# All three depthwise convolutions of a decoder layer on sixteen 32x32 squares of TensorE's array

## The diff under test

The array is used as sixteen squares of 32x32. Four chunks of 128 channels are convolved together: for one tap, sixteen matmuls, each with a 32x32 diagonal (32 partitions by 32 columns), in four turns of four. In each turn the four matmuls use four different row strips and four different column strips of the array and write four different banks. Since row strip i always writes bank i, the channels of the weights' columns are permuted on the host (a swap of 32-channel groups among four chunks) so that bank i comes out as the true chunk i; the returned histories are permuted back. The number of matmuls for one tap of four chunks goes from 4 to 16. The diagonals have 32 columns: those of the 31-tap and 4-tap convolutions are built once for the whole kernel, those of the feed-forward once for each of its 11 groups in each block. The 4-tap convolution runs on four chunks at a time, behind projections 4, 8 and 12, with six input buffers that lie in the tile mixT instead of two of its own; the 31-tap one runs in one pass for each column stretch; the feed-forward's runs on four chunks at a time. Beside the delta rule the feed-forward now has banks 0 to 4, the delta rule banks 5 to 7, and the delta rule's first unit of work is split in two steps.

```diff
+TILE = 32
+SIDE = 128 // TILE
+SLOTS = 6
...
-    return {"z": 32, "glu": 64, "cconv": 32, "ln": 48}.get(u[0], 4)
+    return {"z": 32, "glu": 64, "cconv": 90, "ln": 48}.get(u[0], 4)
+
+
+def passes(b):
+
+    return 2 if BLOCKS[b][1] else len(rngs(b))
...
+    conv = {2 + 4 * p: [("cconv", b, p)] for p in range(passes(b))} if b else {}
...
-        if 0 < c < 13:
-            yield ("qconv", b, c - 1)
-        for u in conv[c * 4 // 3:(c + 1) * 4 // 3]:
+        if c in (4, 8, 12):
+            yield ("qconv", b, c // 4 - 1)
+        for u in conv.get(c, ()):
             yield u
-        if 2 < c < 11:
-            yield ("sq", b, c - 3)
+        if 4 < c < 13:
...
-            yield [("decay", b, t), ("kq", b, t)] + ([("osq", b, t - 1)] if t else [])
+            yield [("decay", b, t)]
+            yield [("kq", b, t)] + ([("osq", b, t - 1)] if t else [])
...
+            if i and q == 0:
+                out.append((4 * nt, [("fconv", b, i - 1)] + ([("upout", b, i - 1)] if ns else [])))
+    out.append((4 * nt, [("fconv", b, 10)] + ([("upout", b, 10)] if ns or b == LASTP else [])))
...
-RINGS = {"all": range(8), "dense": range(4), "delta": range(4, 8)}
+RINGS = {"all": range(8), "dense": range(5), "delta": range(5, 8)}
...
-    qbp = [sb("qbp%d" % i, [128, 3 + 640], BF16) for i in range(2)]
-    qbs = [uniS[:, 4416 + i * 176:4592 + i * 176] for i in range(2)]
+    qbp = [mixT[:].rearrange("p k n -> p (k n)")[:, i * 643:(i + 1) * 643] for i in range(SLOTS)]
+    qbs = [uniS[:, 1408 + i * 176:1584 + i * 176] for i in range(SLOTS)]
...
-    dgc = [sb("dgc%d" % i, [128, 8, 128], BF16) for i in range(2)]
-    dgq = [sb("dgq%d" % i, [128, 4, 128], BF16) for i in range(2)]
-    dgf = [sb("dgf%d" % i, [128, 4, 3, 128], BF16) for i in range(2)]
+    dgc = sb("dgc", [128, 4, CK, TILE], BF16)
+    dgq = sb("dgq", [128, 12, DK, TILE], BF16)
+    dgf = [sb("dgf%d" % i, [128, 4, FK, TILE], BF16) for i in range(2)]
...
             elif kind == "qconv":
-                c = u[2]
-                pe.wait_ge(*done("dgq", b, c))
-                pe.wait_ge(*done("qhead", b, c))
+                cs = range(u[2] * 4, u[2] * 4 + 4)
+                pe.wait_ge(*done("dgq", u[2]))
+                for c in cs:
+                    pe.wait_ge(*done("qhead", b, c))
                 for r, (c0, c1) in enumerate(rngs(b)):
-                    o = take("qconv", b, c, r)
-                    pe.wait_ge(*drained("qkv", b, c, r))
+                    for c in cs:
+                        pe.wait_ge(*drained("qkv", b, c, r))
+                    for c in cs:
+                        take("qconv", b, c, r)
                     n = min(c1, L) - c0
-                    for j in range(DK):
-                        ins = pe.matmul(o[:, 0:n], lhsT=dgq[c % 2][:, j, :], rhs=qbp[c % 2][:, c0 + j:c0 + j + n], start=j == 0, stop=j == DK - 1)
-                    if ns:
+                    for part_s in range(1 + ns):
                         for j in range(DK):
-                            ins = pe.matmul(o[:, L:L + 128], lhsT=dgq[c % 2][:, j, :], rhs=qbs[c % 2][:, 16 * j:16 * j + 128], start=j == 0, stop=j == DK - 1)
-                    ins.then_inc(*fills("qconv", b, c, r))
+                            for turn in range(SIDE):
+                                for i in range(SIDE):
+                                    ci = cs[(i + turn) % SIDE]
+                                    x = qbs[ci % SLOTS][quad(i), 16 * j:16 * j + 128] if part_s else qbp[ci % SLOTS][quad(i), c0 + j:c0 + j + n]
+                                    o = bank("qconv", b, cs[i], r)[quad((i + turn) % SIDE), L:L + 128] if part_s else bank("qconv", b, cs[i], r)[quad((i + turn) % SIDE), 0:n]
+                                    ins = pe.matmul(o, lhsT=dgq[quad(i), ci, j, :], rhs=x, start=j == 0, stop=j == DK - 1)
+                                    if part_s == ns and j == DK - 1 and turn == SIDE - 1:
+                                        ins.then_inc(*fills("qconv", b, cs[i], r))
...
             elif kind == "cconv":
-                k, g = u[2], u[3]
-                if g == 0:
-                    for r in range(len(rngs(b))):
+                p = u[2]
+                r = 0 if ns else p
+                c0, c1 = rngs(b)[r]
+                n = min(c1, L) - c0
+                if p == 0:
+                    pe.wait_ge(*done("dgc", 0))
+                    pe.wait_ge(*done("cbp_head", b))
+                    for kk in range(4):
+                        for rr in range(len(rngs(b))):
+                            pe.wait_ge(*drained("gluv", b, kk, rr))
+                    if ns:
+                        pe.wait_ge(*done("cbs_in", 0))
+                if not (ns and p):
+                    for k in range(4):
                         take("cconv", b, k, r)
-                    if ns:
-                        take("cconvs", b, k)
-                        banks.held.add(banks.of[("cconvs", b, k)][0])
-                    pe.wait_ge(*done("cbp_head", b))
-                    if k == 0:
-                        for kk in range(4):
-                            for r in range(len(rngs(b))):
-                                pe.wait_ge(*drained("gluv", b, kk, r))
-                        if ns:
-                            pe.wait_ge(*done("cbs_in", 0))
-                pe.wait_ge(*done("dgc", b, k, g))
-                nj = 8 if g < 3 else 7
-                for r, (c0, c1) in enumerate(rngs(b)):
-                    o = bank("cconv", b, k, r)
-                    n = min(c1, L) - c0
-                    for jj in range(nj):
-                        j = g * 8 + jj
-                        ins = insp = pe.matmul(o[:, 0:n], lhsT=dgc[g % 2][:, jj, :], rhs=cbp[:, k, c0 + j:c0 + j + n], start=j == 0, stop=j == CK - 1)
-                        if ns:
-                            inss = pe.matmul(bank("cconvs", b, k)[:, 0:128], lhsT=dgc[g % 2][:, jj, :], rhs=cbs[:, k, 16 * j:16 * j + 128], start=j == 0, stop=j == CK - 1)
-                    if ns:
-                        ins = inss
-                    if g == 3 and ns:
-                        banks.held.discard(banks.of[("cconvs", b, k)][0])
-                        inss.then_inc(*fills("cconvs", b, k))
-                        ins = insp
-                    if g < 3:
+                    for k in range(4):
                         banks.held.add(banks.of[("cconv", b, k, r)][0])
-                    else:
-                        banks.held.discard(banks.of[("cconv", b, k, r)][0])
-                        ins.then_inc(*fills("cconv", b, k, r))
-                if g < 3:
-                    ins.then_inc(*sig("dgc_used", b, k, g))
+                for j in range(CK):
+                    for turn in range(SIDE):
+                        for i in range(SIDE):
+                            kin = (i + turn) % SIDE
+                            o = bank("cconv", b, i, r)[quad(kin), L:L + 128] if ns and p else bank("cconv", b, i, r)[quad(kin), 0:n]
+                            x = cbs[quad(i), kin, 16 * j:16 * j + 128] if ns and p else cbp[quad(i), kin, c0 + j:c0 + j + n]
+                            ins = pe.matmul(o, lhsT=dgc[quad(i), kin, j, :], rhs=x, start=j == 0, stop=j == CK - 1)
+                            if j == CK - 1 and turn == SIDE - 1 and p == (1 if ns else r):
+                                ins.then_inc(*fills("cconv", b, i, r))
+                                banks.held.discard(banks.of[("cconv", b, i, r)][0])
...
             elif kind == "fconv":
-                i, a = u[2], u[3]
+                i = u[2]
                 ui = i % 2
                 pe.wait_ge(*done("dgf", b, i))
+                for q in range(4):
+                    pe.wait_ge(*done("uhead", b, i, q))
                 for r, (c0, c1) in enumerate(rngs(b)):
                     n = min(c1, L) - c0
-                    for q in (a, 2 + a):
-                        o = take("fconv", b, i, q, r, ring=ring_of("dense", b))
-                        pe.wait_ge(*done("uhead", b, i, q))
+                    for q in range(4):
                         pe.wait_ge(*drained("up", b, i, q, r))
+                    for q in range(4):
+                        take("fconv", b, i, q, r, ring=ring_of("dense", b))
+                    for part_s in range(1 + ns):
                         for j in range(FK):
-                            ins = pe.matmul(o[:, 0:n], lhsT=dgf[ui][:, q, j, :], rhs=ubp(b, i)[:, q, c0 + j:c0 + j + n], start=j == 0, stop=j == FK - 1)
-                        if ns:
-                            for j in range(FK):
-                                ins = pe.matmul(o[:, L:L + 128], lhsT=dgf[ui][:, q, j, :], rhs=ubs[ui][:, q, 16 * j:16 * j + 128], start=j == 0, stop=j == FK - 1)
-                        ins.then_inc(*fills("fconv", b, i, q, r))
...
+                    n = rngs(b)[r][1] - rngs(b)[r][0]
+                    for k in range(4):
...
-                i, a = u[2], u[3]
-                for r, (c0, c1) in enumerate(rngs(b)):
+                i = u[2]
```

(91 more changed lines are left out.)

104 lines of the change are left out of this document (42 added, 62 removed).

## The program it belongs to

```python
def _causal_dwconv(x, buf, w, b=None):
    K, C = w.shape
    xp = jnp.concatenate([buf.astype(x.dtype), x], axis=1)
    y = lax.conv_general_dilated(xp, w[:, None, :].astype(x.dtype), window_strides=(1,), padding='VALID',
                                 dimension_numbers=('NWC', 'WIO', 'NWC'), feature_group_count=C)
    if b is not None:
        y = y + b.astype(y.dtype)
    return y, xp[:, xp.shape[1] - (K - 1):]
...
    h = _rmsnorm(x, norm_mix_g)
    u = h @ w_in
    c_val, c_gate, qkv, z, b_in, a_in = _split_cols(u)
    conf_out, conf_buf_new = _conformer_conv(c_val, c_gate, conf_buf, conf_dw_w, conf_dw_b, conf_ln_g, conf_ln_b)  # 31 taps
    qkv_c, dn_buf_new = _causal_dwconv(qkv, dn_buf, dn_conv_w)                                  # 4 taps, then SiLU
...
    o, S_new = _gated_delta_chunked(q, k, v, g, beta, S.astype(jnp.float32))
    o = _rmsnorm(o, dn_norm_g) * jax.nn.silu(z.astype(jnp.float32).reshape(Bn, L, DN_HEADS, DN_HEAD_DIM))
    x = x + jnp.concatenate([conf_out, o], axis=-1) @ w_out
    up, ffn_buf_new = _causal_dwconv(_rmsnorm(x, norm_ffn_g) @ w_up, ffn_buf, ffn_conv_w, ffn_conv_b)  # 3 taps
    gate, val = jnp.split(up, 2, axis=-1)
    x = x + (jax.nn.silu(gate) * val) @ w_down
    x = x + (p @ w_ple) * jax.nn.sigmoid(x @ w_ple_gate)
```

## Baseline

| | |
|---|---|
| profiled execution's time, on its slowest core | 1657.6 us |
| its span, first to last instruction of that core | 1657.6 us |
| PE busy | 1404.9 us (85%), 9328 matmuls |
| PE weight loads | 780.7 us (47%), 9328 |
| VectorE busy | 732.4 us (44%) |
| ScalarE busy | 596.4 us (36%) |
| GpSimd busy | 613.5 us (37%) |
| chain of work that ended last | PE 71%, DVE 8%, issue 7%, ACT 6%, DMA 6%, POOL 2% |
| granted TensorE clock, mean of the core | 0.932 |
| HBM traffic | 161 GB/s over the span |

### One profiled run, no edit

One profiled execution on the slowest core, in us unless ns is written; L12 is line 12 of the kernel. 1 busy time (PEld: TensorE's weight loads), 2 busy tenths in 40 slices (PEclk: granted clock), 3 DMA queues, 4 the chain that ended last, 5 costly groups with the idle time before them and its releaser, 6 DMA issues.

```text
span 1657.6 us, 30606 instructions; the slowest of 8 cores (1636.7 to 1657.6 us)
## 1 busy us (share of the span) xinstructions
PE 1404.9 (85%) x9328; PEld 780.7 (47%) x9328; DVE 732.4 (44%) x1279; ACT 596.4 (36%) x1105; POOL 613.5 (37%) x1095
## 2 busy tenths in 40 slices
PE   4877756897989986898999968996999897799995
PEld 2445543444656542344555434553555443355442
DVE  3344545414656453315556354213566525433315
ACT  3442331335434232335444132345444413133204
POOL 4325442563645111654444101652544211343200
PEclk9998857998999997998999989998999999799998
DMA  7640036623535668323434748221443376455461
GB/s 141 147 71 25 13 118 157 106 41 59 102 70 99 133 122 172 75 48 64 77 74 86 160 100 191 52 47 31 84 75 72 63 146 165 85 89 91 73 119 65
DMA packets 31161, 153.66 MB, mean 93 GB/s; under 512 B 3872, under 2 KB 8992, under 8 KB 17184
## 3 DMA queue, kind: packets, MB, share of 16 engines
q0 software_dynamic: 18720, 113.94, 39.3%
q1 hardware_dynamic: 12288, 37.77, 6.9%
HBM read 250.81 MB, written 15.55 MB: 161 GB/s over the span
## 4 chain that ended last, share of the span: by engine, by line
PE 71%; DVE 8%; issue 7%; ACT 6%; DMA 6%; POOL 2%; DVEq 0%; SPq 0%; ACTq 0%; POOLq 0%
PE pb L935 19%; PE pb L968 9%; PE pb L631 7%; PE pb L711 7%; PE pb L949 6%; DMA xt<-x_p 4%; PE pb L643 2%; PE pb L994 2%; PE pb L616 2%; DVE hb L1266 2%; PE pb L806 2%; PE pb L825 2%; PE pb L620 1%; PE pb L922 1%; PE pb L605 1%
## 5 line engine op out<-in xcount | busy, mean ns | idle before, releaser
L935 PE MATMUL pb<-hTf,wr 128*128 128x512 bf16 x1408 | 344.0, 390 | 1.8 <-DVE hTa L1278 1.8
L935 PEld LDWEIGHTS pb<-hTf,wr 128*128 128x128 bf16 x1408 | 134.8, 100 | 142.3 <-issue 17.9
L968 PE MATMUL pb<-wr,uniA 128*128 128x512 bf16 x704 | 158.9, 385 | 9.6 <-issue 5.7
L1787 POOL TENSOR_TENSOR dgf<-ident_b,consts_sb 128x384 bf16<-128x384 bf16 x176 | 142.3, 832 | 0.0
L631 PE MATMUL pb<-hTa,wr 128*128 128x512 bf16 x512 | 126.8, 393 | 8.2 <-ACT tmk L1149 8.2
L1707 POOL TENSOR_TENSOR dgc<-ident_b,consts_sb 128x1024 bf16<-128x1024 bf16 x64 | 119.2, 1869 | 39.3 <-PE pb L711 22.6
L711 PE MATMUL pb<-cbp,dgc 128*128 128x512 bf16 (+2 forms) x620 | 126.1, 343 | 7.5 <-POOL dgc L1707 7.5
L968 PEld LDWEIGHTS pb<-wr,uniA 128*128 128x128 bf16 x704 | 68.8, 99 | 92.4 <-issue 15.0
L1212 ACT ACTIVATE sig<-pb,consts_sb 128x512 f32<-128x512 f32 x110 | 68.4, 623 | 105.5 <-PE pb L949 82.9
L605 PE MATMUL pb<-ident_b,hb 128*128 128x128 bf16 x408 | 37.6, 249 | 77.3 <-DVE hb L1266 65.3
L1161 ACT ACTIVATE PTm<-pb 128x512 bf16<-128x512 f32 x102 | 60.8, 596 | 104.1 <-PE pb L806 103.7
(11 more groups left out here) (337 smaller groups left out, 2584.6 us busy)
## 6 DMA issues: line engine op xcount, KB each, us to landing
wr<-w_up POOLq DMA_DIRECT2D x44, 1024.0 KB, 8.5
wr<-w_in POOLq DMA_DIRECT2D x24, 1024.0 KB, 10.5
wr<-w_down POOLq DMA_DIRECT2D x16, 1024.0 KB, 8.6
xt<-x_p SPq DMA_DIRECT2D x17, 512.0 KB, 11.3
wr<-w_out POOLq DMA_DIRECT2D x8, 1024.0 KB, 8.9
wr<-w_pg POOLq DMA_DIRECT2D x8, 1024.0 KB, 8.9
y_p<-uniC SPq DMA_DIRECT2D x16, 512.0 KB, 3.1
uniC<-x_p SPq DMA_DIRECT2D x13, 512.0 KB, 5.4
```

The costliest lines, as they stand in the source:

```text
L935: ins = pe.matmul(o[:, 0:c1 - c0], lhsT=wbuf(("wu", b, i))[:, kc, q * 128:(q + 1) * 128], rhs=htf(c0, c1)[:, kc, :], start=kc == 0, stop=k ...
L968: ins = pe.matmul(bank("down", b, h, t), lhsT=act_rows(t * 128, t * 128 + 128)[:, k0 + kk, :], rhs=wbuf(("wd", b, h, g))[:, kk, :], start= ...
L1787: ins = pool.tensor_tensor(out=dgf[ui][:, q, :, :], in0=ident_b[:].unsqueeze(1).to_broadcast([128, 3, 128]), in1=fw3[:, :, chunks[q]].unsq ...
```

## Timing with the edit

The kernel now needs 0.8% more time.

The changed kernel took 1673.08 us, the kernel before 1658.71 us in the same runs (medians of five each). The ratio of the runs in which neither die fell to a lower clock is 1.008, with a 95% interval of 1.0046 to 1.0113: slower by 0.8%.

The account below looks back on a forecast made before the run. TensorE was taken to bound the kernel (busy 85% of the span, 71% of the chain of waits). Convolutions at 170 us would save 180 us, 70% or about 126 us reaching the end: 1530 us, range 1460 to 1600.

Parts of the forecast that it names:

- the saving of 180 us: TensorE's three convolutions: sixteen squares at 370 ns make 170 us in all, a saving of 180 us on TensorE.
- the 70% of it that was to reach the end: Whole kernel: 70% of TensorE's saving of 180 us was let through, about 126 us.
- the other costs put down as small: Three banks for the delta rule instead of four, and convolutions that start only when four chunks are drained: called small.
- 351 to 356 us: TensorE's time in the three convolutions before the change: 351 us over 1776 matmuls shown, 356 used for all.
- 370 ns for sixteen squares of one tap: Convolutions on TensorE: time taken for a group of sixteen, as new loads have 32 columns instead of 128; 170 us in all.
- a bound of 235 and one of 460: Sixteen squares, in ns: 235 if all work at once and issue is free (saves 260 us), 460 if issue binds (saves 140).
- shorter filler uncovers more of the delta rule's steps: TensorE from 160 to 420 us, where it already waits: a reason why not all of the 180 us reaches the end.
- the window from 160 to 420 us: Stretch of the kernel before where TensorE already waits: busy for only 198 of 260 us at a clock of 0.85.
- The way to the other side: Squares serialize or weight loads do not hide, 60 ns a pair: 438 us against 356, kernel near 1715 us; slower 0.10.
- 313 us of diagonals: GpSimd loses its diagonals (142, 119 and 52 us), off the path but for 7.5 us of waits.

## Looking back

### Why the prediction was wrong

The forecast was 1530 us, the measured time 1673 us, against 1656 to 1659 before. The main cause: TensorE was relieved of 118 us of convolutions and their waits (299 to 181 us, mean of the cores), and the unchanged work around them took 125 us more, 75 us in waits and 50 us in the same matmuls, of which 34 are the lower clock's. The steps that failed are the saving of 180 us, which was 118, and above all the 70% of it that was to reach the end, with the other costs put down as small: nothing reached it.

**How long the convolutions were.** The forecast put them at 351 to 356 us by adding up the busy time of groups in the profile. A group's busy time is the union of its own matmuls, and a matmul of 512 columns is listed with 380 to 390 ns although the next starts after some 216 ns, so the tails of interleaved groups were counted twice. Counted once, they were busy for 289 us, and 299 with the waits before them. This takes 52 of the promised 180 us.

**What sixteen squares take.** The forecast took 370 ns for sixteen squares of one tap, 170 us in all, between a bound of 235 and one of 460. (The second rests on eight small matmuls read as 29 ns apart; the trace has 25 ns, which makes 400.) In sum this was near: 181 us with waits, of which 112 are busy and 69 are waits (37 before the 31-tap matmuls, 22 before the feed-forward's, 10 before the 4-tap ones). But it is the mean of two cases. In short runs sixteen squares of 512 columns start within 190 ns (64 matmuls in 0.76 us, 12 ns each, in the 4-tap convolution), and the next projection starts 1.07 us after the first of the 64, or 267 ns for sixteen: not much more than one matmul took before. In the 31-tap convolution, 496 matmuls in one run, each takes 23 to 31 ns. The timeline of the first such run in the changed kernel, PE (start us, us, line, count, idle before):

```profile
137.06 1.19 PE L738 MATMUL pb<-cbp,dgc 32*32 32x384 bf16 x82 [0.86 <-issue]
141.20 2.20 PE L738 MATMUL pb<-cbp,dgc 32*32 32x384 bf16 x128 [2.95 <-issue]
144.65 2.79 PE L738 MATMUL pb<-cbp,dgc 32*32 32x384 bf16 x128 [1.26 <-issue]
148.38 2.79 PE L738 MATMUL pb<-cbp,dgc 32*32 32x384 bf16 x128 [0.94 <-issue]
151.83 0.79 PE L738 MATMUL pb<-cbp,dgc 32*32 32x384 bf16 x30 [0.66 <-issue]
```

The matmuls come in lots of 128, which with their weight loads are 256 instructions, 3.45 to 3.73 us apart, and TensorE stands still in between for nothing that the profile shows. The instruction queue's packets are of 16384 bytes, which is 64 bytes for each of 256 instructions, and in this run they begin 3.4 to 3.9 us apart. The whole execution had 127 of them, against 85 before. On none of the eight cores do two of them begin less than 3.2 us apart, and in the kernel before never less than 8.1. With all columns behind the first tap cut to 32 the kernel took 1671 us, as long as with all of them, and lots of 128 still came 3.5 to 3.7 us apart. So a long run of squares is bound by the fetching of instructions, not by the array. It follows that a pass over 128 columns costs as much as one over 512: both runs of 496 in block 3 took 13.0 to 13.4 us. The blocks with such a narrow pass are the ones whose projections (block 3, 138.6 to 162.3 us) or first part (block 0, 287.5 to 308.0 us) grew. Not all of it is the narrow pass: the new banks alone, which left the whole as it was, brought the projections of block 3 to 147 us. In block 0 it is the 31-tap squares: with that convolution back on the full array and the rest of the change kept, the first part took 292 us. With the long run cut into four in the later blocks, and projections in between, many of its matmuls follow every 15 ns, the projections of block 3 take 147 us, and the kernel takes 1661 us, 1.0% less than with the long run. That is as much as the change lost: the long run decides that it is slower rather than equal.

The Trainium skill, "Runtime: NRT & Kernel Launch", section Instruction fetch mechanics, says that instructions are refilled in 16 KiB blocks of 256 and that crossing to the next block is mostly hidden. The trace agrees with the block. That it is hidden agrees with the kernel before, whose TensorE waited 6 us in all for nothing that the profile shows; in the changed kernel it is 76 us, and a block is used up in 1.3 to 2.8 us where the next comes after 3.5.

**How much comes through.** The forecast let 70% of the saving through to the end, and called small what the banks and the grouping in fours would cost. Of 118 us, nothing came. This was its largest error. Three runs separate what is due to what:

- A mere cut of the work comes through well. The kernel before with most taps left out had 210 us less of convolution and took 1507 us, 9.3% less (155 us, or 74% of it); 58 us were given back in waits and clock. So the share of 70% was near for a faster convolution that changes nothing else.
- The rest of the change gives back more. With the same taps left out, the changed kernel took 1551 us, 44 us more. Its other waits are 48 us longer: among them before the next up-projection (3 to 16 us), the sums for the q/k norms, which now get four chunks at a time (27 to 38), and the narrow projection behind each block's norms (5 to 14). The last grows with the new banks alone as well (4 to 11 us with all taps), where the time stays the same; with all taps, on the changed kernel's slowest core, 14.7 us of it are one wait in block 3 for VectorE's addition to xt, which waited for x_p to land. Which part of the rest (the grouping in fours, the order, the banks together with them) costs how much of the 44 us, no run separates.
- The feed-forward's squares alone, in runs of 48 or 96, mostly at 10 to 20 ns a matmul, took 45 us from TensorE and left the time as it was (ratio 0.9989, 0.996 to 1.0018).

The forecast had named this way ("shorter filler uncovers more of the delta rule's steps") and kept it to the window from 160 to 420 us. It acts wherever the delta rule runs beside the feed-forward. Its steps need TensorE, then VectorE or ScalarE, then TensorE; feed-forward work on TensorE hides the middle. With less of it, TensorE's waits before the levels of the delta rule grew from 46 to 64 us, and the five tiles of block 3 took 287.7 us instead of 272.9. With the feed-forward's squares as the only change it was 63 us and 286.0 us, with the new banks alone 44 us and 274 us: most of this is the feed-forward's squares. It also acts among the projections: the waits before the sums for the q/k norms grew from 7 to 35 us, and with the 31-tap convolution back on the full array they were 10 us, since its work stands again between VectorE's squares and the matmuls that wait for them. That the delta rule's stage got longer rather than stayed equal is not settled: the four banks are now filled together and emptied together, and VectorE's and ScalarE's copies for the delta rule stand behind them, but no run separates this from the shift of the steps against each other. The new bank split by itself is not it: alone it gave 1664 us, ratio 1.0009 (0.9992 to 1.0027).

**The clock.** The forecast saw the low clock of the window from 160 to 420 us as given. It moves with the waits: the time at half clock (1.2 GHz of 2.4) went from 218 to 331 us a core, and most of the rise lies in the stages where the starved 31-tap runs are: from 78 to 123 us in block 0, and from 12 to 58 us in the projections of block 3. With the 31-tap convolution back on the full array it was 269 us, so these squares account for some 60 of the 113 us. Unchanged matmuls then last longer: in the changed kernel the same eight matmuls of a projection take 1.90 us at a granted clock of 1.0 and 3.59 us at 0.5. The q/k/v and z projections, before and changed:

```profile
L631 PE MATMUL pb<-hTa,wr 128*128 128x512 bf16 x512 | 126.8, 393 | 8.2 <-ACT tmk L1149 8.2
```

```profile
L649 PE MATMUL pb<-hTa,wr 128*128 128x512 bf16 x512 | 140.9, 428 | 9.8 <-ACT tmk L1170 4.4 <-DVE qkT L1435 2.8 <-DVE vb L1442 1.1
```

The same 512 matmuls are busy for 14 us longer. Over all unchanged matmuls it is 50 us. They are busy at half clock for 189 us instead of 121, and 68 us at half clock do the work of 34, so 34 of the 50 us are the clock's. The other 16 are spread over many groups, and no run shows their cause. The kernel whose taps behind the first have 32 columns, in which TensorE waits most before the 31-tap matmuls (51 us, against 37 changed and 8 before), has the most half clock (395 us).

**The way to the other side.** The forecast's reason for a slower kernel was that squares serialize at 60 ns a pair, a price for which it had no row. They do not (12 ns in short runs). The kernel is slower for another reason, which the forecast did not name as a danger to the sign: four times the instructions in one run.

**GpSimd.** The forecast counted 313 us of diagonals as off the path but for 7.5 us of waits. GpSimd lost 268 us, since the new diagonals take some 45, and the kernel did not gain: this step was right.

### What to carry to other kernels

Before costing a speed-up of one kind of matmul, count its time once over the whole engine's timeline, and ask what waits stand where that work stood: where it hid another chain's steps, those steps come into view when it is removed, and part of the saving is given back (here 58 of 210 us for a mere cut, and all of it for the change as a whole). Splitting a matmul into squares multiplies instructions; here runs of 48 to 128 matmuls with wide ones between them were mostly quick, runs of 496 were not, and a narrow pass cost as much as a wide one. Where a cut leaves idle gaps, unchanged matmuls may slow as well, as here by 34 us: look at the granted clock by stage before and after.

### What was not expected of the hardware

- Sixteen 32x32 squares with a new diagonal each start 10 to 12 ns apart in short runs (64 of 512 columns in 0.76 us, 96 of 384 and 128 columns in 0.97 us), so the loads, listed with 88 ns each, are hidden. A load of a full 128x128 diagonal was listed with 97 ns in the kernel before: the smaller load is hardly shorter. The Trainium skill, "TensorE: Matmul & The Clock Gate", Part 3 on packing small matmuls, gives about 4 ns of issue for each further square of a pack on top of one matmul's length. For sixteen of 512 columns that would be, as an estimate from that figure, one matmul's length and 60 ns more. The trace does not contradict it: with 216 ns from one such matmul of the kernel before to the next it makes 276 ns, and four packs with what followed them took 267 ns each; eight packs in a row took 242 ns each (128 matmuls in 1.94 us).
- In runs of 496 TensorE's instructions came in blocks of 256, and the blocks' packets began 3.2 us apart or more on every core, mostly 3.4 to 3.9, with 512 columns as with 32. After some long runs the next convolution was starved as well: a 4-tap run of 128 in block 3 took 5.7 us, with a stop of 3.4 us before its last three matmuls, where one with its instructions at hand took 1.3 in block 0.
- Before a convolution of four chunks TensorE often stood for 0.5 to 1.1 us with no releaser shown, 20 us in all before the feed-forward's, even in runs of 48. With one tap it was 20 us still (mean of the cores). Thirteen waits on semaphores stand there in the program; that they are the cause was not tried.
